# GpSimd's queue issues the history's row loads

## The diff under test

GpSimd issues the fourteen row loads instead of SyncE. Tiles 0 and 1 wait for the ninth of the ten first transfers (`ROWS_AFTER` is 8); tile t + 2 is issued just ahead of the reciprocal root of tile t and waits, as before, until the square of tile t is done. All other transfers stay on SyncE, in their order.

```diff
@@ -304,6 +304,7 @@
 FIRST_LOADS += [(2 * k + IN_HALVES, 2 * k + IN_HALVES + 2) for k in range(IN_HALVES, KD)]
+ROWS_AFTER = len(FIRST_LOADS) - 2
 LOAD_OF = [n for n, (a, b) in enumerate(FIRST_LOADS) for _ in range(a, b)]
@@ -557,12 +558,6 @@
-            def load_rows(t):
-                if t >= 2:
-
-                    sp.wait_ge(ssq_ready, norm_of(t - 2) + 1)
-                sp.dma_start(x_rows[:, t % 2, :], t_in["hist_rows"][t]).then_inc(rows_loaded[t % 2], 16)
-
@@ -605,9 +600,6 @@
                 load_chunk(i)
-                if chunk[0] == "x" and chunk[1] < HT:
-                    for t in {3: (0, 1), 4: (2,), 5: (3,), 6: (4, 5), HT - 1: (HT - 2, HT - 1)}.get(chunk[1], (chunk[1] - 1,)):
-                        load_rows(t)
@@ -661,9 +653,20 @@
+            def load_rows(t):
+                if t >= 2:
+
+                    pool.wait_ge(ssq_ready, norm_of(t - 2) + 1)
+                nc.gpsimd.dma_start(x_rows[:, t % 2, :], t_in["hist_rows"][t]).then_inc(rows_loaded[t % 2], 16)
+
+            pool.wait_ge(first_loaded[ROWS_AFTER], 16)
+            load_rows(0)
+            load_rows(1)
             for step in POOL_ORDER:
                 what = step[0]
                 if what == "mean":
+                    if step[1] + 2 < HT:
+                        load_rows(step[1] + 2)
                     rsqrt(norm_of(step[1]))
```

## The program it belongs to

```python
def rms_norm(x, gain):
    x32 = x.astype(jnp.float32)
    y = x32 * lax.rsqrt(jnp.mean(x32 * x32, axis=-1, keepdims=True) + NORM_EPS)
    return (y * gain.astype(jnp.float32)).astype(x.dtype)

def gla_branch(h, w_in, w_gate2, b_gate, out_gain):
    q, k, v, g_lr, r, xq = split_cols(h @ w_in, GLA_SPLITS)
    ...
    z = (g_lr @ w_gate2 + b_gate).astype(jnp.float32)
    log_alpha = (jax.nn.log_sigmoid(z) / GLA_TAU).reshape(B, T, GLA_HEADS, GLA_DK)
```

## The kernel as it stood

| | before |
|---|---|
| three runs, us | 552.17, 567.41, 618.09 (median 567.41) |
| profiled execution, us | 552.35 |
| its span on the slowest core, us | 550.5 (all cores 548.3 to 550.5) |
| PE busy | 538.5 us, 98% |
| DVE, ACT, POOL busy | 346.6 (63%), 299.0 (54%), 49.3 us (9%) |
| chain that ended last | PE 92%, DMA 3%, DVE, ACT, POOL and issue 1% each |
| `x_rows` loads | 14 of 512 KB, SyncE's queue, median 5.6 us to landing |

### Profiler output for the unedited kernel

One profiled execution on the slowest core, in us unless ns is written; L12 is line 12 of the kernel. 1 busy time (PEld: TensorE's weight loads), 2 busy tenths in 40 slices (PEclk: granted clock), 3 DMA queues, 4 the chain that ended last, 5 costly groups with the idle time before them and its releaser, 6 DMA issues.

```text
span 550.5 us, 8935 instructions; the slowest of 8 cores (548.3 to 550.5 us)
## 1 busy us (share of the span) xinstructions
PE 538.5 (98%) x3446; PEld 489.2 (89%) x3446; DVE 346.6 (63%) x537; ACT 299.0 (54%) x505; POOL 49.3 (9%) x56
## 2 busy tenths in 40 slices
PE   7999999999999999999999999999999999999995
PEld 7999999998888788889989998899999989898984
DVE  4559799989766754365345757466565565655555
ACT  5769987776434224344565645355554454545443
POOL 0001201000134213000010003000000000000002
PEclk9999999999999999999999999999999999999999
DMA  8987761066222311944344347646555565656502
GB/s 229 295 266 232 228 187 45 2 196 205 101 67 68 115 39 58 291 148 154 115 154 153 102 167 234 213 127 223 183 181 179 186 188 182 201 166 201 183 36 76
DMA packets 25065, 87.76 MB, mean 159 GB/s; under 512 B 3038, under 2 KB 3422, under 8 KB 24640
## 3 DMA queue, kind: packets, MB, share of 16 engines
q1 hardware_dynamic: 24880, 87.19, 49.4%
q10 hardware_dynamic: 144, 0.00, 0.0%
HBM read 86.13 MB, written 1.05 MB: 158 GB/s over the span
## 4 chain that ended last, share of the span: by engine, by line
PE 92%; DMA 3%; DVE 1%; ACT 1%; POOL 1%; issue 1%; SPq 0%; POOLq 0%; DVEq 0%
PE banks L1439 28%; PE banks L1445 28%; PE banks L1444 28%; PE banks L1601 2%; DMA first_raw<-in_first 1%; DMA raw<-in_weights 1%; PE banks L1666 1%; PE banks L1716 1%; PE banks L1530 1%; POOL queries L646 1%; PE banks L1694 1%; PE banks L1668 1%; PE banks L1519 1%; PE banks L1548 0%; PE banks L1726 0%
## 5 line engine op out<-in xcount | busy, mean ns | idle before, releaser
L1009 DVE TENSOR_TENSOR w_lo<-raw,w_hi 128x1024 fp32r<-128x1024 f32 (+1 forms) x137 | 168.3, 1234 | 112.8 <-ACT w_hi L699 112.6
L699 ACT ACTIVATE w_hi<-raw 128x1024 fp32r<-128x1024 f32 (+1 forms) x137 | 142.7, 1046 | 102.6 <-PE banks L1439 89.5
L1439 PE MATMUL banks<-m_hi,w_hi 128*128 128x256 f32 x288 | 82.1, 285 | 0.0
L1445 PE MATMUL banks<-m_hi,w_lo 128*128 128x256 f32 x288 | 81.4, 282 | 0.0
L1444 PE MATMUL banks<-m_lo,w_hi 128*128 128x256 f32 x288 | 80.9, 281 | 0.0
L1439 PE MATMUL banks<-wk_hi,w_hi 128*128 128x264 f32 x208 | 59.9, 288 | 0.5 <-DVE g_parts L1009 0.5
L1445 PE MATMUL banks<-wk_hi,w_lo 128*128 128x264 f32 x208 | 58.9, 283 | 0.0
L1444 PE MATMUL banks<-wk_lo,w_hi 128*128 128x264 f32 x208 | 58.9, 283 | 0.0
L1439 PEld LDWEIGHTS banks<-m_hi,w_hi 128*128 128x128 f32 x288 | 54.3, 188 | 1.5 <-DVE m_lo L1022 0.2
L1444 PEld LDWEIGHTS banks<-m_lo,w_hi 128*128 128x128 f32 x288 | 54.4, 189 | 1.4
L1445 PEld LDWEIGHTS banks<-m_hi,w_lo 128*128 128x128 f32 x288 | 54.2, 188 | 0.0
(11 more groups left out here) (195 smaller groups left out, 1058.4 us busy)
## 6 DMA issues: line engine op xcount, KB each, us to landing
raw<-in_weights SPq DMA_DIRECT2D x108, 512.0 KB, 4.5
x_rows<-in_hist_rows SPq DMA_DIRECT2D x14, 512.0 KB, 5.6
raw<-in_hist_features SPq DMA_DIRECT2D x16, 448.0 KB, 4.4
raw<-in_hist_columns SPq DMA_DIRECT2D x13, 512.0 KB, 7.0
first_raw<-in_first SPq DMA_DIRECT2D x6, 456.0 KB, 9.8
xres<-in_own_rows SPq DMA_DIRECT2D x1, 1024.0 KB, 9.2
mem_rows<-in_mem SPq DMA_DIRECT2D x1, 1024.0 KB, 6.3
mem_cols<-in_mem_columns SPq DMA_DIRECT2D x1, 1024.0 KB, 10.6
```

Source lines behind the costliest of these rows:

```text
L699: return nc.scalar.activation(to, source, ACT.Copy, **more)
L1009: return nc.vector.tensor_tensor(to, a, b, ALU.subtract)
L1439: first = pe.matmul(to, left[0], right[0], start=start, stop=False)
L1445: return pe.matmul(to, left[1], right[0], start=False, stop=stop)
```

## Expected

TensorE, busy 98% of the span, was taken to bound the kernel. 552.35 us, minus 0.5 us for the first weights, plus 2 us of waits at the next pair's gate logits, gave 554 us, range 549.5 to 566 us.

## Measured

Change in run time: +1.5%.

| | before | after |
|---|---|---|
| runs, us | 552.17, 553.08 | 560.84, 561.55, 561.81 |
| ratio to before | | 1.0147 (95% interval 1.0116 to 1.0179) |
| span of the slowest core, us | 550.5 | 560.0 |
| PE busy, us | 538.5 | 544.0 |
| rest of the span, us | 12.0 | 16.0 |

By the ratio the kernel became 1.5% slower, about 8 us. Of the 9.5 us between the two spans, 4.0 us are time without a matmul and 5.5 us are matmuls that took longer.

What follows compares the result with a forecast made beforehand.

Steps and rivals of the forecast that it cites:

- SyncE's waits for squares were not what it waited for: SyncE's twelve waits for squares, 54.4 us, go; column chunks are issued earlier, but TensorE did not wait for them: nothing directly.
- At most 2.4 us to win on the first weights: Two row loads behind the ninth first transfer clear 1 MB ahead of the last weights; of 2.4 us waits, 0.5 us won.
- The first rows land after 5.6 us: Rows issued after the ninth transfer, used at 15.98 us: first tile at about 22 us, second between 23 and 28 us.
- 4.2 us of slack ahead of the first rank transposes: Second tile's key rows done at 27.26 us, transposed by TensorE at 31.50 us; this slack absorbs most of the delay.
- The next pair is issued later: The second pair of row loads goes out later; its gate logits have less slack, costing 2 us of TensorE waits.
- Nothing for the clock: The forecast sum held no term for a fall of TensorE's granted clock.
- GpSimd's issuing delays only roots that nobody waits for: GpSimd's own time for issuing row loads delays only reciprocal roots nobody waited for; no cost counted.
- The slow way: Rows behind SyncE's run-ahead, seven pairs at 13.6 us: 24 us late, about 20 reach the end, 572 us; over 2% slower: 0.11.

## Looking back

### Why the prediction was wrong

The forecast was 554 us, 1.65 us over the 552.35 us of the profiled execution, within 2%. The changed kernel took 560.84 to 561.81 us, 1.47% more than before. The direction was right, and the time stayed within 2%; the size was off by a factor of five.

**Main cause.** The rows lost their place in SyncE's queue. There, they went out ahead of the own rows and of the columns of later tiles. On GpSimd's queue they share the 16 DMA engines with whatever SyncE has sent, and SyncE, freed of its waits for the squares, had sent up to six tiles of columns and 1 MB of own rows. While tile 0's rows were under way, SyncE's queue had 79.3% of the engines' time, and for the first 4.7 us nearly all of it (97.5%). Tile 0's rows took 10.27 us and tile 2's 8.98 us, tile 3's square began at 39.26 us instead of 30.41, and TensorE's first gate logits at 44.55 us instead of 37.68. With nothing of SyncE's beside the rows of tiles 2 and 3, still on GpSimd's queue, these needed 3.6 and 5.1 us and the logits began at 38.47 us. With all loads on SyncE, but the rows placed behind the columns, the kernel took 562.45 to 563.34 us, where the kernel before took 553.65 to 554.92. So it is the place, not the issuing engine, that makes the logits late.

The time did not come back whole. With nothing beside those two tiles' rows the kernel took 557.00 to 558.11 us, where the kernel before took 551.66 to 554.17 (0.88% more). There the own rows went out later, and tile 8's rows beside them took 10.3 us to land; the longer TensorE waited behind that, the longer the core's span (550.4 us without a wait, 555.3 us with 2.5 us). No run took this wait away.

Point by point:

- *TensorE bounds the kernel, and SyncE's waits for squares were not what it waited for.* Right. Yet the 54.4 us of waiting were not idle slack: they kept later bytes behind the rows, and to remove them counted as nothing. By themselves they were not enough either. With SyncE made to wait for the squares again the kernel took 561.11 to 561.67 us, with the own rows alone sent later (they then went out at 26.12 us, beside tile 2's and tile 3's rows) 561.61 to 563.97 us, and with both 557.25 to 559.44 us.
- *At most 2.4 us to win on the first weights; 0.5 us counted.* Not shown. That wait is 0.5 us on the slowest core after, but 3.0 us on another core of the same execution, and between 0.3 and 2.6 us on the cores before.
- *The first rows land after 5.6 us, the median over all fourteen.* This is the step that failed. The median was even 4.9 us afterwards, but it belongs to the later tiles. Between 10 and 30 us the DMA share of the kernel before was 0.94 to 0.96, and its first six row loads, taken alone, had a median landing of 9.4 us. The first landing took 10.27 us and that of tile 2's rows 8.98 us, in a backlog that the change itself had made longer.
- *4.2 us of slack ahead of the first rank transposes.* The row was read rightly. The second square came 7.0 us late (30.17 against 23.17 us), and the transposes 2.65 us (34.15 against 31.50 us), behind a wait of 4.03 us.
- *The next pair is issued later, 2 us of waits counted for it.* The mechanism was right and the term was mis-sized. The gate logits of that pair began 5.29 us after tile 3's square; in the kernel before it was 7.27 us, so the slack was about 2 us. Tile 3's square came 8.85 us late, and the logits 6.87 us.
- *Nothing for the clock.* Missing. Behind the waits on the slowest core the granted clock fell from 2.4 to 1.2 GHz (0.50) for about 3.4 and 6.8 us, which took 1.7 and 3.4 us of full clock (by the means of 0.83, 0.70 and 0.96 in the stretches from 30 to 60 us). The second fall put another 2.85 us between the first and the second logits. With idle matmuls in the waits the clock stayed up on cores 0, 3, 6 and 7 of a traced execution, and on cores 1 and 2 it fell; the stretch between the logits was 6.37 us again on core 3. But the kernel's time was the same, 560.94 to 561.79 us, although the slowest core of each of the three runs with this time had a mean clock of 0.995 or 0.996, against 0.987 to 0.990 in the changed kernel. So what the clock costs the kernel as a whole is not shown.
- *GpSimd's issuing delays only roots that nobody waits for.* Right: 0.53 to 0.75 us each, and no engine waits for a root in the stretch.
- *The slow way: every row at the slowest landing, 572 us.* Did not come. After the first four landings (7.2 to 12.9 us) one more was long, 8.2 us for tile 5; the others took 3.6 to 5.4 us, and the loss was complete at 54 us.

With the terms measured on the slowest cores the sum is 552.35 + 6.87 + 2.85 = 562.1 us, against 561.81 us for the profiled execution.

The Trainium skill ("DMA: Bandwidth & Descriptors", section "Issuing engines are not separate DMA queues") says that transfers issued by different engines end up on the same 16 DMA engines and interleave; the trace agrees, with 79.3% and 20.4% of the engines' time for the two queues. The same page (section "Anatomy of one DMA — SWDGE (gpsimd) path") gives 2.0 us plus the bytes over 436 GB/s for one transfer, by which 512 KB would take an estimated 3.2 us; the shortest landing in the changed kernel is 3.6 us, and with the engines busy it is up to 12.9 us.

### What to carry to other kernels

A queue is also an order: before a transfer moves to another queue, list what it stood ahead of, and what the issuing engine sends once its wait is gone. Take a landing time from the stretch in which the transfer will run, not from the median over all of them, and add the bytes that will then be under way. When an early wait of TensorE is to be priced, follow it through its second and third consumer, where the slack is another, and look at what the clock does behind it.

### What the hardware showed that was not expected

- A transfer that yields its place is not the only loser: with the first rows issued at 10.7 us, ahead of their need, ScalarE got the columns of tile 3 at 25.54 us, where the kernel before had them at 20.26 us and the changed kernel at 19.84 us.
- A load on an idle queue does not at once get its turn on busy engines: when GpSimd issued two row loads at 16.5 us behind SyncE's backlog, its queue had 1.0% of the engines' time for 4.7 us and 36.7% after that. With nothing of SyncE's under way its first packets started 1.1 us after the issue.
- The granted clock fell to 0.50 after 4.03 us without matmuls, and stayed there for about 3.4 us although TensorE was full again; after the second wait, which was broken by a few transposes, for about 6.8 us. On a core where 1.22 us of waiting were left among filled ones, it fell too.
